# A hybrid decoder step: the output projection's first two units are moved ahead of the norm of y

**Profiler page.** One profiled execution on the slowest core, in us unless ns is written; L12 is line 12 of the kernel. 1 busy time (PEld: TensorE's weight loads), 2 busy tenths in 40 slices (PEclk: granted clock), 3 DMA queues, 4 the chain that ended last, 5 costly groups with the idle time before them and its releaser, 6 DMA issues.

```text
span 1934.8 us, 32034 instructions
## 1 busy us (share of the span) xinstructions
PE 1744.6 (90%) x13877; PEld 1563.9 (81%) x13877; DVE 1015.7 (52%) x1343; ACT 661.4 (34%) x648; POOL 57.3 (3%) x153
## 2 busy tenths in 40 slices
PE   5988989997777868977995999999999999999997
PEld 3866878886655646646993999999999999999996
DVE  2334444444566423534446566656556566565566
ACT  3333131214643441113323443333333333333344
POOL 3000000000000000010000100000000000000000
PEclk9989999999788975688998999999999999999999
DMA  9777787987378970066871445445454545545441
GB/s 343 255 253 252 274 309 248 341 311 263 117 253 304 380 255 1 20 231 212 279 270 44 153 155 172 161 166 169 159 174 154 174 157 170 163 165 169 158 153 67
DMA packets 183079, 389.52 MB, mean 201 GB/s; under 512 B 7636, under 2 KB 16068, under 8 KB 182642
## 3 DMA queue, kind: packets, MB, share of 16 engines
q1 hardware_dynamic: 179488, 375.68, 56.3%
q0 software_dynamic: 2752, 9.24, 1.3%
q10 hardware_dynamic: 698, 2.55, 0.4%
HBM read 377.03 MB, written 10.41 MB: 200 GB/s over the span
## 4 chain that ended last, share of the span: by engine, by line
PE 81%; DVE 7%; DMA 4%; ACT 4%; issue 3%; SPq 0%; ACTq 0%; DVEq 0%
PE ps L781 14%; PE ps L780 14%; PE ps L782 14%; PE ps L761 6%; PE ps L762 6%; PE ps L763 6%; PE ps L741 4%; PE ps L702 4%; DMA raw<-in_w_in_dram 2%; PE ps L958 1%; PE ps L1104 1%; PE ps L991 1%; PE ps L1095 1%; DVE wlo L1675 1%; PE ps L713 1%
## 5 line engine op out<-in xcount | busy, mean ns | idle before, releaser
L1675 DVE TENSOR_TENSOR wlo<-raw,whi 128x2048 fp32r<-128x2048 f32 x145 | 330.8, 2289 | 215.1 <-ACT whi L1354 213.5
L780 PE MATMUL ps<-h2hi,whi 128*128 128x288 f32 x1408 | 416.9, 296 | 12.3 <-DVE wlo L1675 12.3
L1354 ACT ACTIVATE whi<-raw 128x2048 fp32r<-128x2048 f32 x144 | 275.7, 1916 | 422.8 <-PE ps L782 371.7
L781 PE MATMUL ps<-h2lo,whi 128*128 128x288 f32 x1408 | 417.4, 296 | 0.0
L782 PE MATMUL ps<-h2hi,wlo 128*128 128x288 f32 x1408 | 417.1, 296 | 0.0
L780 PEld LDWEIGHTS ps<-h2hi,whi 128*128 128x128 f32 x1408 | 267.9, 190 | 12.9 <-issue 11.9
L781 PEld LDWEIGHTS ps<-h2lo,whi 128*128 128x128 f32 x1408 | 264.8, 188 | 0.0
L782 PEld LDWEIGHTS ps<-h2hi,wlo 128*128 128x128 f32 x1408 | 264.8, 188 | 0.0
L761 PE MATMUL ps<-hhi,whi_in 128*128 128x288 f32 x704 | 209.6, 298 | 7.9 <-DVE wlo L1675 7.9
L762 PE MATMUL ps<-hlo,whi_in 128*128 128x288 f32 x704 | 209.0, 297 | 0.0
L763 PE MATMUL ps<-hhi,wlo 128*128 128x288 f32 x704 | 208.9, 297 | 0.0
(11 more groups left out here) (426 smaller groups left out, 2423.8 us busy)
## 6 DMA issues: line engine op xcount, KB each, us to landing
raw<-in_w_ffn_in_dram SPq DMA_DIRECT2D x88, 1024.0 KB, 5.0
raw<-in_w_ada_dram SPq DMA_DIRECT2D x85, 1024.0 KB, 8.5
raw<-in_w_in_dram SPq DMA_DIRECT2D x44, 1024.0 KB, 5.3
raw<-in_w_ffn_out_dram SPq DMA_DIRECT2D x44, 1024.0 KB, 5.0
kring<-in_cache_k_dram SPq DMA_DIRECT2D x64, 512.0 KB, 6.7
vring<-in_cache_v_dram SPq DMA_DIRECT2D x64, 512.0 KB, 6.0
raw<-in_w_out_dram SPq DMA_DIRECT2D x13, 1024.0 KB, 7.6
araw<-in_w_ada_dram SPq DMA_DIRECT2D x8, 1024.0 KB, 18.4
```

What stands on the lines that cost most here:

```text
L780: mm(o, high[:, q, cols], xh, start=(first and q == 0), stop=False)
L781: mm(o, high[:, q, cols], xl, start=False, stop=False)
L1354: fn(high_of(g), landed_at(u), ACT.Copy).then_inc(hi_ready, 1)
L1675: tt(low_of(u), landed_at(u), high_of(g).bitcast(F32), SUB).then_inc(lo_ready, 1)
```

**Timings so far.**

| | before |
|---|---|
| time, median of 3 runs | 1940.61 us (1940.59 to 1948.87) |
| the profiled execution's own time | 1936.9 us |
| its span | 1934.8 us |
| busy: PE, DVE, ACT | 90%, 52%, 34% |
| granted TensorE clock, mean | 0.935 |
| 860 to 871 us: PE busy, granted clock | 4.18 of 11.00 us, 0.75 |
| 871 to 877 us | 6.00 of 6.00 us, 0.61 |
| 877 to 881 us | 3.97 of 4.00 us, 1.00 |
| 881 to 894 us | 0.21 of 13.00 us, 0.69 |
| 894 to 900 us | 6.00 of 6.00 us, 0.54 |
| 900 to 910 us | 10.00 of 10.00 us, 1.00 |

**Task.**

```python
# mixer: a state-space half (y, 1024 wide) and an attention half (o, 1024 wide)
y, ssm_new = ssd_chunked(xs, dt, a, bm, cm, ssm_h0, chunk)   # samples start from ssm_h0 (8 states)
y = y + d_skip[:, None] * xs
y = y.reshape(b, L, D_SSD) * silu(z)
y = rmsnorm(y.reshape(b, L, 2, 512), g_ssd_norm)             # the norm of y: two groups of 512
o = sb_attention(q, k, v, ...)
out = concatenate([y, o], -1) @ w_out                        # the output projection, 2048 x 2048
# beside it, for every sequence:
mod = silu(c) @ w_ada + b_ada                                # 2048 x 12288
# after it: x = x + g1 * rmsnorm(out), then a ConvFFN with w_ffn_in and w_ffn_out
```

**Change tried.**

- The order of units becomes two "g", four "a", and then two "g" and two "a" in turn (two "a" at the end). The counts of units are unchanged.
- The loads of the first two "g" and two of the "a" are issued before the third sample state's load; the other loads follow once all new states are written out, as before.
- ScalarE splits the two units after rounds 1 and 3 of the states, VectorE after rounds 2 and 4 (counted from 0). They go to other places of `whi`, and `rg` is moved.
- TensorE multiplies unit 0 right after the states (it waits for the last new state), then sums the squares of y (into other banks of PSUM), then multiplies unit 1, then the four "a".
- ScalarE: the high part of the third unit comes first, then the two roots; the high part of y comes after that of the fourth unit. VectorE: the norm of y, then the low parts of the third and fourth unit, then the low part of y.

```diff
-    OUTPUT = "ggaa" * (QUARTERS * OUT_GROUPS // 2)
+    OUTPUT = "gg" + "aaaa" + "ggaa" * (QUARTERS * OUT_GROUPS // 2 - 1) + "aa"
+    EARLY = 4
...
-        rg = at("rg", [P, G, T], D + 24064)
+        rg = at("rg", [P, G, T], D + 55296)
...
-            return whi_in[g % HIGH][:] if g < QUARTERS * PROJ_GROUPS else whi[:, g % HIGH]
+            return whi_in[g % HIGH][:] if g < QUARTERS * PROJ_GROUPS else whi[:, (2 * g + 1) % HIGH]
...
             for b in range(NB):
+                if b == 2:
+                    sp.wait_ge(silu_done, 1)
+                    sp.wait_ge(dtE_full, SC)
+                    mixing(OUTPUT[:EARLY])
                 if b >= 2:
                     sp.wait_ge(hn_out, b - 1)
                 sp.dma_start(h0[:, b % 2], state_ssm[0, b].rearrange("(c a) d n -> (a d) c n", a=P // PD))\
                     .then_inc(h0_full[b % 2], 16)
-
-
-            sp.wait_ge(silu_done, 1)
-            sp.wait_ge(dtE_full, SC)
-            for i in range(BETWEEN):
-                ada()
             for half in range(2):
                 sp.wait_ge(hn_dma[half], 16 * (NB // 2))
...
+            mixing(OUTPUT[EARLY:])
...
-            pe.wait_ge(ysq_ready, 1)
-            for g in range(G):
-                sums(sq1, range(g * GCH, (g + 1) * GCH), g)
-
-
-            for i in range(BETWEEN):
-                ada()
+            pe.wait_ge(hn_out, NB)
+            pe.wait_ge(ov_lo, 1)
             for kind in OUTPUT:
                 if kind == "a":
+                    if pos.ada == FIRST + MIXER.count("a"):
+                        pe.wait_ge(root_ready, 1 + G)
                     ada()
                 else:
                     n = pos.g - QUARTERS * PROJ_GROUPS
-                    if n == 0:
-                        pe.wait_ge(ov_lo, 1)
                     if n == 2 * OUT_GROUPS:
                         pe.wait_ge(y_lo, 1)
                     product(lambda k: (yhi[:, k, :], ylo[:, k, :]) if k < SC else (ohi[:, k - SC, :], olo[:, k - SC, :]))
+                    if n == 0:
+                        pe.wait_ge(ysq_ready, 1)
+                        for g in range(G):
+                            sums(sq1, range(g * GCH, (g + 1) * GCH), 6 + g)
...
                 fn(h0T[b % 2][:].rearrange("p (b x) -> p b x", b=2), ps[:, 0:2, :], ACT.Copy).then_inc(h0T_out, 1)
+                if b in (1, 3):
+                    act.wait_ge(yo_out, 1)
+                    hi()
...
-                if n + 2 < QUARTERS * (PROJ_GROUPS + OUT_GROUPS):
+                if n == QUARTERS * PROJ_GROUPS:
                     hi()
+                    roots()
+                elif n + 2 < QUARTERS * (PROJ_GROUPS + OUT_GROUPS):
+                    hi()
+                if n == QUARTERS * PROJ_GROUPS + 1:
+                    high_y()
...
                 i.then_inc(hn_out, 1)
+                if b in (2, 4):
+                    lo()
...
-            rows_of()
-            lo()
-            lo()
-            n, a = QUARTERS * PROJ_GROUPS, FIRST + MIXER.count("a") + BETWEEN
+            n, a = QUARTERS * PROJ_GROUPS, FIRST + MIXER.count("a")
...
                     if n + 2 < QUARTERS * (PROJ_GROUPS + OUT_GROUPS):
                         lo()
+                    if n == QUARTERS * PROJ_GROUPS + 1:
+                        low_y()
```

More of the change, by code:

```diff
@@ L127, in hybrid_step @@
     OUT_GROUPS = KC // MC
-    FIRST, BETWEEN = 2 * RING, RING
+    FIRST = 2 * RING
     MIXER = ("gggaaaa" * (PROJ_GROUPS // 3) + "g" * (PROJ_GROUPS % 3) + "aaaa") * QUARTERS + "aaaa"
-    OUTPUT = "ggaa" * (QUARTERS * OUT_GROUPS // 2)
+    OUTPUT = "gg" + "aaaa" + "ggaa" * (QUARTERS * OUT_GROUPS // 2 - 1) + "aa"
+    EARLY = 4
     PREPARED = {16: 1, 24: 2, 40: 3}
     BEFORE_OUT = FIRST + len(MIXER)
-    BEFORE_FFN = BEFORE_OUT + BETWEEN + len(OUTPUT)
-    ring = Ring("a" * FIRST + MIXER + "a" * BETWEEN + OUTPUT + "g" * (3 * RING * FC // MC),
+    BEFORE_FFN = BEFORE_OUT + len(OUTPUT)
+    ring = Ring("a" * FIRST + MIXER + OUTPUT + "g" * (3 * RING * FC // MC),
                 (0, FIRST, BEFORE_OUT, BEFORE_FFN), DEPTHS)
@@ L494, in _, with mixing @@
             sp.wait_ge(tok_dma, 16 * 6)
+            def mixing(kinds):
+                for kind in kinds:
+                    if kind == "a":
+                        ada()
+                    else:
+                        q, g = product_of(pos.g)
+                        load(rows(w_out_v, q, g * GC))
+                        pos.g += 1
             for b in range(NB):
+                if b == 2:
+                    sp.wait_ge(silu_done, 1)
+                    sp.wait_ge(dtE_full, SC)
+                    mixing(OUTPUT[:EARLY])
                 if b >= 2:
@@ L499, in _ @@
                     .then_inc(h0_full[b % 2], 16)
-            sp.wait_ge(silu_done, 1)
-            sp.wait_ge(dtE_full, SC)
-            for i in range(BETWEEN):
-                ada()
             for half in range(2):
                 sp.wait_ge(hn_dma[half], 16 * (NB // 2))
-            for kind in OUTPUT:
-                if kind == "a":
-                    ada()
[L511 to L514, removed]
+            mixing(OUTPUT[EARLY:])
             def fo(r):
@@ L1518, in _, with roots, high_y @@
             fn(sq1[:], yT[:], ACT.Square).then_inc(ysq_ready, 1)
[L1519 to L1530, removed]
+            def roots():
+                for g in range(G):
+                    root(6 + g, rg[:, g], GCH * P)
+            def high_y():
+                act.wait_ge(y_normed, 1)
+                for k in range(SC):
+                    i = fn(yhi[:, k, :], yT[:, k, :], ACT.Copy, scale=vecT[:, 1, V_GS + k:V_GS + k + 1])
+                i.then_inc(y_hi, 1)
             for n in range(QUARTERS * PROJ_GROUPS, QUARTERS * (PROJ_GROUPS + OUT_GROUPS)):
@@ L2129, in _, with low_y @@
             i.then_inc(y_normed, 1)
[L2130 to L2134, removed]
-            rows_of()
-            lo()
-            lo()
-            n, a = QUARTERS * PROJ_GROUPS, FIRST + MIXER.count("a") + BETWEEN
+            def low_y():
+                dve.wait_ge(y_normed, 1)
+                dve.wait_ge(y_hi, 1)
+                for k in range(SC):
+                    i = stt(ylo[:, k, :], yT[:, k, :], vecT[:, 1, V_GS + k:V_GS + k + 1], yhi[:, k, :].bitcast(F32), MUL, SUB)
+                i.then_inc(y_lo, 1)
+            n, a = QUARTERS * PROJ_GROUPS, FIRST + MIXER.count("a")
             for kind in OUTPUT:
```

**Effect.** Faster: a run takes 0.79% less time than it did.

| | before | after |
|---|---|---|
| time, median | 1943.15 us (5 runs) | 1930.80 us (5 runs, 1928.04 to 1939.97) |
| ratio | 1 | 0.9921, 95% interval 0.9896 to 0.9947 |
| the profiled execution's own time | 1936.9 us | 1934.29 us |
| its span | 1934.8 us | 1932.1 us |
| busy: PE, DVE, ACT | 90%, 52%, 34% | 91%, 53%, 34% |

The kernel is faster by 0.8%, about 15 us by the ratio (10 to 20 us by its interval; the two medians differ by 12.4 us).

A forecast was written before the change was run, and what follows sets the result against it. It took TensorE's wait for the norm of y as the bound where the change acts. Two products (13 us), plus up to 2 us, minus up to 3, became 1940.6 - 14.6 = 1926.0 us; range 1921 to 1931 in 8 of 10 cases.

The forecast's parts named there:

- two products fill the wait: TensorE behind the states: two products run while y is gated, squared, summed and normed, leaving 13 us less work afterwards.
- TensorE keeps what it gains: After the first products and w_ada units TensorE is busy without a gap, so what is gained before should last.
- the states don't pay for the splits put between their rounds: Splits inside the states cost little: VectorE idles 2.43 us where 2.29 are put, ScalarE over 5 us.
- the norm would start later than before: ScalarE splits the reloaded third unit before the roots, so y's norm begins near 885 us instead of 877.12.
- the reload of product 0's slot: Product 0 ends about 873 us; its slot reloads in 7.6 us, behind two w_ada loads, to about 881.
- the two allowances beside the two products: On the 13 us: plus up to 2 us for higher clock, minus up to 3 if fourth unit or y's splits are late.
- The forecast gain of 14.6 us: Whole kernel: 1940.6 us less 14.6 us gives 1926.0 us; chance of over 0.5% faster 0.83.
- a higher clock: TensorE from the third product on: up to 2 us gained beside the two products if the clock is higher.
- the level it was taken from: The whole kernel's time before the change, 1940.6 us, from which the forecast gain was subtracted.

**Why the prediction was right in direction and size, and where it missed.**

**The main cause.** The kernel gained because TensorE was given work that doesn't hang on the norm of y, and because the split of y no longer stands between that norm and the next weights. From the samples' part of y to four w_out and six w_ada units done, it went from 59.84 to 44.75 us, and TensorE's waits in there from 18.5 to 4.7 us. Each half was measured alone. With only y's split moved behind the first weight splits the stretch took 51.46 us, so 8.4 us of 15.1; with only the early splits and products it took 51.25 us, so 8.6; together they give less than the sum of the two, 17.0 us. The change as it stands gained next to nothing by the product ahead of the sums of squares: with the sums put back ahead of the products, and ScalarE's roots right behind its squares, the stretch took 45.24 us. But that is two effects that cancel. With the roots ahead of the reload in both, the product ahead of the sums makes 37.59 us of 45.24, and the place of the roots in the changed kernel lost 7.2 of these 7.7 us again.

**Right: two products fill the wait, so the rest is two products shorter (13.0 us), and TensorE keeps what it gains.** The third product started 26.6 us after the samples' part of y, where before the first one had started 28.6 us after it. The stretch behind lasted 1009.7 us before and 1010.7 us after, within the 1009.3 to 1010.9 us that the other kernels show.

**Right: the states don't pay for the splits put between their rounds.** From the first state's load to the samples' part of y both kernels took 154.4 us (154.4 to 157.1 in the four others, and 157.0 in the one of them that splits nothing early); VectorE still waited 0.23 us for TensorE behind such a split, where it had idled 2.43 us before.

**Right: the norm would start later than before, since ScalarE's roots stand behind a split that waits for a reload.** It started 17.7 us after the samples' part of y, in place of 11.9. With the roots moved ahead of that split it started after 10.7 us, TensorE's last wait vanished, and the stretch took 37.59 us. The Trainium skill, in "PSUM — Partial Sum Buffer", section "Engine vs sequencer instructions", says that "ScalarE/VectorE/GpSimdE queues are strict FIFO". The trace agrees: ScalarE sat idle 5.13 us ahead of the third split, and its two roots of 0.5 us each came after it, though the sums they needed had ended at 888.6.

**Mis-sized: the reload of product 0's slot.** The prediction put 8 us between the end of product 0 and the weights' arrival (7.6 us of load, behind two others). It was 6.0 us, from 884.5 to 890.5, of which the load itself took 5.76. So the norm and the third product came 2 us sooner than forecast, at 17.7 and 26.6 us behind the samples' part of y, where 885 and 894 us, that is 19.8 and 28.8 us behind it, were forecast. Of the two allowances beside the two products neither was called on: the fourth unit and y's splits cost TensorE no wait, and the third product ran its first 5.5 us at a granted clock of 0.50, as the first had done before (0.54 from 894 to 900 us).

**Luck in the sum.** The forecast gain of 14.6 us is 1.6 us more than its two products of 13.0, and the prediction does not work these 1.6 out; the one item that it names on that side is a higher clock, up to 2 us. In the changed kernel that gain did not come. The earlier reload gave 2.0 us in its place, which with the two products makes 15.0 of the 15.1 us that the stretch shows. So the size came out as well as it did because one error made up for another.

**Mis-sized: the level it was taken from.** 14.6 us were taken off 1940.61 us, the median of three runs. Five runs gave 1943.15, and 22 later ones 1947.44. So the measured 1930.80 us lies only 0.2 us inside the forecast 1921 to 1931, although the stretch gained no less than forecast (the medians of five runs each differ by 12.4 us). Executions differ ahead of that stretch: in six profiled ones the attention stage took 258.6 to 267.5 us, 258.6 and 261.3 in the two kernels that load nothing early and 259.1 to 267.5 in the four that do. The early loads go out only behind that stage, at 755.7 us in the changed kernel, and that the change has a part in its length is not shown.

**What to carry to other kernels.**

Where a busy engine waits for a serial chain of other engines, look for work that doesn't hang on that chain, and check that its preparation doesn't stand behind the chain in another engine's list; either half alone gave about 8.5 us here, both 15.1. Then look for short steps of the chain that stand behind a load in an in-order list: two roots of 0.5 us each behind a split that waited for weights cost 7.2 us. Judge a new order only once such a wait is gone: the product ahead of the sums of squares seemed worth 0.5 us (45.24 to 44.75) while the roots waited, and was worth 7.7 us when they did not. When two profiled executions differ by less than the gain, cut both at the same events and compare stretch by stretch.

**What was not expected of the hardware.**

TensorE's granted clock fell after dense work had begun, not only in gaps. Right behind the states the first product ran at 0.94 for a microsecond, then at 0.50, the lower of its two levels, from 878 to 881 us, with TensorE busy all the time, and at 0.95 after that; with the roots moved ahead it was the same, 0.53 over 3.6 us. Ahead of the product were 1.1 us of waiting and 2 us of small transposes; no run here shows which of them, if either, brought the fall. Behind the later gap of 4.7 us the clock was 0.50 for 5.5 us, and where that gap was gone it stayed at 1.00. The Trainium skill, "TensorE: Matmul & The Clock Gate", section "HAM oscillation — how this bites in real kernels", says that waits between groups of matmuls put the engine back to its slow rate; the trace agrees for the gap of 4.7 us.

The attention stage, with the same instructions in all six kernels, took from 258.6 to 267.5 us. The longer it took, the lower was its mean granted clock: 0.87 at 258.6 and 259.1 us, 0.83 at 267.5. No run here shows why, or which of the two brings the other.
